# Layer 0 recurrence: three merged 64x128 groups of 192 moving columns per chunk, 128-row stacked output and state products, sample output from the old state

**Profiler page.** The page is one execution under the profiler, slowest core; times in us unless marked ns, Lnnn a source line. Parts: engine busy times, 40 slices in busy tenths (PEclk is TensorE's granted clock), DMA queues, the critical chain, the costliest instruction groups (busy, mean ns, idle before and its releaser), DMA issues.

```text
span 1414.4 us, 29672 instructions
## 1 busy us (share of the span) xinstructions
PE 1081.6 (76%) x12793; PEld 635.1 (45%) x12793; DVE 469.6 (33%) x1233; ACT 256.9 (18%) x672; POOL 127.4 (9%) x176
## 2 busy tenths in 40 slices
PE   7999999987676666766667899989766657567674
PEld 4577899653323333333324565655323323233332
DVE  3636566552221212212122562444212212122123
ACT  4223333301101011010112241111111101111012
POOL 4000399100000000000001010100000000000000
PEclk9999999989889888878798898998988978889788
DMA  9532500699999999999999266489999999999994
GB/s 337 166 104 70 125 4 4 204 426 427 426 429 428 429 428 428 430 428 429 427 426 304 67 157 231 143 334 388 427 428 428 428 428 430 429 427 429 428 427 203
DMA packets 80908, 463.51 MB, mean 328 GB/s; under 512 B 24530, under 2 KB 43228, under 8 KB 55804
## 3 DMA queue, kind: packets, MB, share of 16 engines
q1 hardware_dynamic: 79180, 456.01, 79.6%
q0 software_dynamic: 1648, 6.33, 1.7%
HBM read 455.73 MB, written 6.59 MB: 327 GB/s over the span
## 4 chain that ended last, share of the span: by engine, by line
DMA 45%; PE 45%; DVE 6%; issue 2%; ACT 1%; SPq 1%; POOL 0%; POOLq 0%; DVEq 0%; ACTq 0%
DMA slot<-in_exp_w_up 42%; PE bank L825 8%; PE bank L1357 7%; PE bank L1349 5%; PE bank L1145 5%; PE bank L1364 4%; DMA slot<-in_exp_w_down 3%; PE bank L1214 2%; PE bank L1037 2%; PE bank L1028 1%; PE bank L869 1%; PE bank L883 1%; SPq L396 1%; PE bank L795 1%; PE bank L964 1%
## 5 line engine op out<-in xcount | busy, mean ns | idle before, releaser
L1357 PE MATMUL bank<-slot,arena 128*32 128x256 f32 x3968 | 306.5, 435 | 221.3 <-DMA slot<-in_exp_w_up 220.2
L1357 PEld LDWEIGHTS bank<-slot,arena 128*32 128x32 f32 x3968 | 131.3, 123 | 374.2 <-issue 176.4
L1555 ACT COPY arena<-bank 32x256 f32<-32x256 f32 x252 | 91.6, 364 | 634.9 <-PE bank L1364 632.7
L1349 PE MATMUL bank<-h,arena 128*32 128x256 f32 x1536 | 140.5, 518 | 20.1 <-DVE arena L1928 20.1
L1932 DVE STREAM_TRANSPOSE arena<-bank 128x256 f32<-128x256 f32 x64 | 28.8, 450 | 344.7 <-PE bank L1349 344.6
L1364 PE MATMUL bank<-slot,arena 128*32 128x256 f32 x1984 | 120.9, 385 | 4.9 <-DMA slot<-in_exp_w_down 4.9
L1349 PEld LDWEIGHTS bank<-h,arena 128*32 128x32 f32 x1536 | 66.6, 150 | 87.9 <-issue 50.4
L1416 PE MATMUL bank<-arena 128*128 128x512 f32 x128 | 70.9, 640 | 33.3 <-ACT arena L1555 22.7
L631 POOL TENSOR_SCALAR arena<-arena 128x1 f32<-128x1 f32 (+2 forms) x18 | 4.6, 255 | 1018.4 <-ACT h L1532 978.7
L1364 PEld LDWEIGHTS bank<-slot,arena 128*32 128x32 f32 x1984 | 65.3, 112 | 51.1 <-issue 7.7
L2326 DVE TENSOR_TENSOR x<-bank,x 128x512 f32<-128x512 f32 x64 | 44.1, 691 | 125.3 <-PE bank L1416 125.0
(11 more groups left out here) (419 smaller groups left out, 1250.7 us busy)
## 6 DMA issues: line engine op xcount, KB each, us to landing
slot<-in_exp_w_up SPq DMA_DIRECT2D x124, 2048.0 KB, 21.5
slot<-in_exp_w_down SPq DMA_DIRECT2D x62, 2048.0 KB, 17.0
slot<-in_w_out SPq DMA_DIRECT2D x4, 2048.0 KB, 8.7
arena<-in_exp_w_up SPq DMA_DIRECT2D x4, 2048.0 KB, 23.6
slot<-in_w_in SPq DMA_DIRECT2D x3, 2048.0 KB, 9.6
slot<-in_w_in SPq DMA_DIRECT2D x4, 1536.0 KB, 7.3
slot<-in_w_in SPq DMA_DIRECT2D x5, 1024.0 KB, 7.3
slot<-in_cache_mem_k SPq DMA_DIRECT2D x4, 1024.0 KB, 12.3
```

The costliest lines, as they stand in the source:

```text
L1349: last = pe.matmul(ps[0][strip * CAP:(strip + 1) * CAP, 0:DW], G[:, t, :], h[:, t, strip * DW:(strip + 1) * DW], start=(t == 0), stop=(t = ...
L1357: last = pe.matmul(ps[bank][strip * CAP:(strip + 1) * CAP, 0:2 * FW], xs[par][:, k, :], up_cols(wup[slot_j], k, strip), start=(k == 0), st ...
L1555: last = act.copy(Y4[CAP * j:CAP * (j + 1), DW * u:DW * (u + 1)], ps[6 + j % 2][CAP * u:CAP * (u + 1), 0:DW])
```

**Starting point.**

| what | value |
|---|---|
| time, median of 3 (lowest to highest) | 1411.93 us (1410.62 to 1415.37) |
| the profiled execution: its own time, span in the trace | 1416.21 us, 1414.4 us |
| mean granted TensorE clock | 0.885 |
| busy: TensorE, VectorE, ScalarE, GpSimd | 76%, 33%, 18%, 9% |
| DMA moved, mean rate | 463.51 MB, 328 GB/s |
| chain that ended last, by engine | DMA 45%, TensorE 45%, VectorE 6% |
| of it, waits for the experts' first weights (in_exp_w_up) | 42% |
| of it, products of the recurrence (L1145) | 5% |

**Computes.**

```python
def step(S, inp):
    r_t, k_t, v_t, kk_t, b_t, d_t = inp
    sa = jnp.einsum('bhij,bhj->bhi', S, -kk_t)
    S = S * d_t[:, :, None, :] + sa[..., None] * b_t[:, :, None, :] + v_t[..., None] * k_t[:, :, None, :]
    return S, jnp.einsum('bhij,bhj->bhi', S, r_t)
...
S_fin, y = lax.scan(step, S0.astype(f32), tuple(seq_major(t) for t in (r4, k4, v4, kk, kk * a4, d4)))
...
    rows = lax.map(run_block, (hf[row_tok].reshape(n_blocks, MOE_BLOCK, D), block_expert))
```

**Patch.** Per chunk, six rounds of 64x64 products (NT, Bn, Kn, MT, PT, QT) become three groups G0, G1, G2: the stationary operand holds the two keys of a head side by side (64 rows, 128 columns, made by ScalarE copies), the moving one holds three operands of 64 columns. VectorE masks 128 of the 192 result columns of each head pair, ScalarE copies the other 64. The output and state products (Y and Z) take both inputs stacked in 128 rows. The second of the two products in RHS becomes a round of its own (MV) whose result VectorE adds. VectorE forms N's two masked copies in one instruction. The samples' output is worked out from the old state and two dot products, so that both row sums come ahead of the rank-one updates; GpSimd works in quarters, its scratch lies in h and no longer in a weight buffer, and two of its gate operations become twelve small ScalarE ones. SyncE stores the prompt's state, then waits for GpSimd's last update, and stores the samples' state. The second chunk of the output weights is loaded without waiting for the samples.

```diff
-ROUNDS = {"N": "dve", "NT": "dve", "Bn": "act", "Kn": "act", "Vn": "act", "X2": "act", "X2T": "act", "MT": "dve", "U1": "dve",
-          "X4": "act", "X4T": "act", "PT": "dve", "U2": "dve", "RHS": "act", "X8T": "act", "QT": "dve", "U3": "dve",
+ROUNDS = {"N": "dve", "G0": "dve", "G1": "dve", "G2": "dve", "Vn": "act", "X2": "act", "X2T": "act", "MV": "act", "U1": "dve",
+          "X4": "act", "X4T": "act", "U2": "dve", "RHS": "dve", "X8T": "act", "U3": "dve",
           "W1": "act", "S0": "act", "H1": "dve", "H2": "dve", "H3": "dve", "Z": "dve", "Y": "act"}
 
 
 def weave():
 
-    early = ["N", "NT", "Bn", "Kn", "Vn", "X2", "X2T", "MT", "U1", "X4", "X4T", "PT", "U2", "X8T", "QT", "U3", "RHS"]
-    steady = [(0, "W1"), (1, "N"), (1, "NT"), (0, "S0"), (1, "Bn"), (1, "Kn"), (0, "H1"), (1, "X2"), (1, "X2T"), (0, "H2"), (1, "Vn"), (1, "MT"),
-              (0, "H3"), (1, "U1"), (1, "X4"), (1, "X4T"), (0, "Z"), (1, "PT"), (1, "U2"), (1, "X8T"), (0, "Y"), (1, "QT"), (1, "U3"), (1, "RHS")]
-    kept = ("Bn", "Kn", "PT", "QT")
+    early = ["N", "G0", "G1", "G2", "Vn", "X2", "X2T", "MV", "X4", "X4T", "U1", "X8T", "U2", "U3", "RHS", "W1"]
+    steady = [(1, "N"), (1, "G0"), (1, "G1"), (0, "S0"), (1, "G2"), (1, "Vn"), (0, "H1"), (1, "X2"), (1, "X2T"), (0, "H2"), (1, "X4"), (1, "X4T"),
+              (1, "U1"), (0, "H3"), (1, "X8T"), (1, "U2"), (0, "Z"), (1, "MV"), (1, "U3"), (0, "Y"), (1, "RHS"), (1, "W1")]
     seq = [(0, n) for n in early]
     for c in range(NCH - 1):
-        seq += [(c + d, n) for d, n in steady if not (c + d == NCH - 1 and n in kept)]
-    return seq + [(NCH - 1, n) for n in ("W1", "Bn", "S0", "Kn", "H1", "PT", "H2", "QT", "H3", "Z", "Y")]
+        seq += [(c + d, n) for d, n in steady]
+    return seq + [(NCH - 1, n) for n in ("S0", "H1", "H2", "H3", "Z", "Y")]
...
+        QUART = 16
+        Dq = [h[0:DROWS, n, :].rearrange("p (i j) -> p i j", i=QUART) for n in range(3)]
...
+        cUa, cUb, cMV, cZout = (k3(mflat[:, a:a + PAIRS * C], PAIRS) for a in (0, PAIRS * C, 3 * T + 6 * TS * PAIRS, 8 * T))
...
-                        sp.wait_ge(s["dec_sum"], 4)
-                        sp.wait_ge(s["qn_ps"], 3)
+                        sp.wait_ge(s["c_act"], c_at(NCH - 2, "Y", 1))
                     load_chunk(lambda b: [k3(b[:, 0:KT * w], KT)], [A["w_out"][l].rearrange("(k p) n -> p k n", p=128)[:, :, c0:c0 + w]])
                     if (l, n) == (1, 0):
                         sp.wait_ge(s["g_ps"], 10)
@@ -507,10 +513,14 @@
                 sp.dma_start(br[:, 0:4], A["router_bg"][l:l + 1, :].broadcast_to([128, 4])).then_inc(s["router_w"], 16)
                 sp.dma_start(br[:, 4:36], A["router_be"][l:l + 1, :].broadcast_to([128, 32])).then_inc(s["router_w"], 16)
                 if l == 0:
+                    sp.wait_ge(s["t_act"], T_STATE_OUT + 1)
+                    for u in range(2):
+                        sp.dma_start(O["prompt_rwkv_S"][0, 0].rearrange("(q u) i j -> u i q j", u=2)[u], cZout[64 * u:64 * u + 64, :, :]).then_inc(s["rw_stored"], 16)
+
+                if l == 0:
+                    sp.wait_ge(s["dec_half"], 12)
                     for u in range(2):
                         sp.dma_start(state(O["sample_rwkv_S"])[u], wch[2][sample_rows[u], :]).then_inc(s["dec_out"], 16)
-
-                if l == 0:
...
-                for half in range(2):
-                    pieces(half, Dt, S, lambda i: row(3), ALU.mult).then_inc(s["dec_half"], 1)
-                pool.wait_ge(s["dec_half"], 2)
-                link(pieces(0, DS, S, lambda i: row(5), ALU.mult))
-                link(pieces(1, DS, S, lambda i: row(5), ALU.mult))
-                for half in range(2):
-                    pool.wait_ge(s["dec_sum"], half + 1)
-                    link(pieces(half, Dt, lambda i: row(4), lambda i: col(Dsa, i), ALU.mult))
-                    link(pieces(half, DS, S, P_, ALU.subtract))
-                    link(pieces(half, Dt, lambda i: row(1), lambda i: col(Dv[:, 2, :], i), ALU.mult))
-                    pieces(half, DS, S, P_, ALU.add).then_inc(s["dec_half"], 1)
-                    pool.wait_ge(s["dec_half"], 2 * half + 3)
-                    pieces(half, Dt, S, lambda i: row(0), ALU.mult).then_inc(s["dec_half"], 1)
-
-                pool.wait_ge(s["t_dve"], T_SCALED)
-                pool.wait_ge(s["pj_out"], 45)
-                link(pool.tensor_tensor(vld, vld, vec(V_LB), ALU.add))
-                link(pool.tensor_tensor(vld, vld, vg, ALU.mult))
-                pool.tensor_tensor(vg, vg, vec(V_LG), ALU.mult).then_inc(s["gated"], 1)
-                pool.wait_ge(s["gated"], 1)
-                pool.wait_ge(s["t_dve"], 7)
-                pool.tensor_tensor(yc[:, :, EARLY], yc[:, :, EARLY], vg[:, :, EARLY], ALU.mult).then_inc(s["e_gate"], 1)
-
-                pool.wait_ge(s["t_act"], T_STATE_OUT + 1)
-                for u in range(2):
-                    pool.dma_start(O["prompt_rwkv_S"][0, 0].rearrange("(q u) i j -> u i q j", u=2)[u], cZout[64 * u:64 * u + 64, :, :]).then_inc(s["out_stored"], 16)
+                for quarter in range(4):
+                    if quarter > 1:
+                        pool.wait_ge(s["dec_sum"], 2 * quarter - 2)
+                    pieces(quarter, part(2 * quarter), S, row(3), ALU.mult).then_inc(s["dec_half"], 1)
+                    pool.wait_ge(s["dec_half"], 2 * quarter + 1)
+                    link(pieces(quarter, S, S, row(5), ALU.mult))
+                    if quarter > 0:
+                        pool.wait_ge(s["dec_sum"], 2 * quarter - 1)
+                    pieces(quarter, part(2 * quarter + 1), S, row(0), ALU.mult).then_inc(s["dec_half"], 1)
+
+                pool.wait_ge(s["lb_in"], 1)
+                pool.tensor_tensor(vld, vld, vg, ALU.mult).then_inc(s["gated"], 1)
+                pool.wait_ge(s["dec_sum"], 8)
+                pool.wait_ge(s["dec_half"], 8)
+                for quarter in range(4):
+                    link(pieces(quarter, part(quarter), row(4), col(Dsa), ALU.mult))
+                    link(pieces(quarter, S, S, part(quarter), ALU.subtract))
+                    link(pieces(quarter, part(quarter), row(1), col(Dv[:, 2, :]), ALU.mult))
+                    pieces(quarter, S, S, part(quarter), ALU.add).then_inc(s["dec_half"], 1)
+                    pool.wait_ge(s["dec_half"], 9 + quarter)
+                    if quarter == 1:
+                        pool.wait_ge(s["lg_in"], 1)
+                        pool.wait_ge(s["t_dve"], 7)
+                        pool.tensor_tensor(yc[:, :, EARLY], yc[:, :, EARLY], vg[:, :, EARLY], ALU.mult).then_inc(s["e_gate"], 1)
...
+                def own(b, lt, rh):
+
+                    for hf, q, u in HEADS:
+                        last[hf] = pe.matmul(ps[b + hf][side(u), C * q:C * (q + 1)], lt(u, 3 * hf + q), rh(u, 3 * hf + q), start=True, stop=True)
+
+                def by_side(b, lt, rh, qs=range(PAIRS), w=C, rows=lambda u: slice(0, 128)):
+
+                    for n, q in enumerate(qs):
+                        for u in range(2):
+                            last[u] = pe.matmul(ps[b + u][rows(u), w * n:w * (n + 1)], lt(u, q), rh(u, q), start=True, stop=True)
+
+                last = [None, None]
+
+                def rows_out(b, lt, rh, lt2, rh2):
+
+                    for hf, q, u in HEADS:
+                        pe.matmul(ps[b + hf][side(u), C * q:C * (q + 1)], lt(u, 3 * hf + q), rh(u, 3 * hf + q), start=(q == 0), stop=False, skip_group_check=True)
+                    for hf, q, u in HEADS:
+                        last[hf] = pe.matmul(ps[b + hf][side(u), C * q:C * (q + 1)], lt2(u, 3 * hf + q), rh2(u, 3 * hf + q), start=False, stop=True,
+                                             skip_group_check=True)
...
-                    group(c, name, *{
-                        "N": ((cA, cB),), "NT": ((cB, cA),), "Bn": ((cB, lamI[c]),), "Kn": ((cK, lamI[c]),), "Vn": ((cV, I6),),
-                        "X2": ((N, NT),), "X2T": ((NT, N),), "MT": ((cK, cA),), "U1": ((X2T, Ua),),
-                        "X4": ((X2T, X2),), "X4T": ((X2, X2T),), "PT": ((cB, cR),), "U2": ((X4T, Ub),),
-                        "X8T": ((X4, X4T),), "QT": ((cK, cR),), "U3": ((X2T, Ua),), "W1": ((No, Ub),),
-                        "RHS": ((cA, Z), (N, Vn)), "S0": ((Ub, X4T),), "H1": ((X2, X4),), "H2": ((X2, X2T),), "H3": ((X2, X4T),),
-                        "Y": ((Z, cR), (X2T, NT), (Vn, QT)), "Z": ((Bn, X2T), (Kn, Vn))}[name])
+                    if name == "G0":
+                        pe.wait_ge(s["c_kb"], c + 1)
+                        pe.wait_ge(s["c_lam"], c + 1)
+                    b = ready(c, name)
+                    if name in GS:
+                        g = GS.index(name)
+                        by_side(b, mine(KB), three, qs=range(2 * g, 2 * g + 2), w=3 * C)
+                    elif name == "Vn":
+                        by_side(b, cV, eye, rows=lambda u: side(1 - u))
+                    elif name == "MV":
+                        own(b, MT, lambda u, q: XV[u][side(1 - u), q, :])
```

(154 more changed lines are left out.)

52 lines of the change are left out of this document (29 added, 23 removed).

**Outcome.** The edit hardly moved the run time (+0.23%).

The changed kernel takes 1417.73 us (median of 20 runs, 1413.21 to 1420.11) against 1413.65 us before (20 runs, 1410.62 to 1417.21). The ratio is 1.0023, 95% interval 1.0015 to 1.0031: slower, by some 3 to 4 us, where about 9 us less was forecast. The profiled execution has a span of 1416.7 us and took 1418.28 us; that of before had 1414.4 us.

A forecast was written before the change was run, and what follows sets the result against it. TensorE's issue of small products paces the recurrence, then the weight stream bounds. TensorE's 8 to 16 us saving, less 3 us, ends the recurrence about 9 us earlier; the stream starts near 260 instead of 268 us: 1403 us, between 1395 and 1410.

The forecast's parts named there:

- what sets the end: After the recurrence: the saturated weight stream sets the end, so only its start counts, held back 9.7 us by the samples' store.
- the smaller of two shifts: Recurrence ending about 9 us earlier, stream starting near 260 instead of 268 us: alike, and all of the smaller arrives.
- the way to the other side: Strongest case against: wide groups don't overlap and GpSimd's last updates hold the store; stream 1 us later, time 1413 us.
- the updates that hold the store from behind a second wait: End of recurrence, half of the contrary case: GpSimd's last updates, behind its second wait, hold the store and the weights.
- wide groups that don't overlap: TensorE's recurrence, half of the contrary case: row halves of 192-column products don't run together, 161 ns each instead of half.
- Slower: Whole kernel: the change makes it slower, chance 0.06, against 0.81 for faster by over 0.3% and 0.13 for within 0.3%.
- GpSimd ends near 250 us: GpSimd in the recurrence: from 167 us some 71 us of work with two waits between, ending near 250 us.
- the weights start at 268 us in the kernel before: Start of the weight stream: 268 us before the change, near 260 us after it, with 9.7 us for the store.
- TensorE saves 8 to 16 us: TensorE's recurrence: 23.6 us of small products go, wide products add 8 to 15 us, leaving 8 to 16 us saved.
- 3 us are given back and 9 arrive: Recurrence: VectorE's masks and sums, evictions and the last chunk's latency take back 3 us; it ends about 9 us earlier.

**Why the prediction was wrong.**

**The main cause.** The kernel is slower because the store of the samples' new state goes out later, 266.93 instead of 264.43 us, and the experts' weights, which land in that state's buffer, start 3.0 us later (278.01 instead of 275.01 us). The store waited for GpSimd's last rank-one update; half of these updates stood behind a gate multiplication that had itself waited 8.5 us for VectorE's squares of the first 128 tokens' output. With that one multiplication moved to VectorE the weights started at 273.56 us and the kernel took 1409.71 us, 0.9987 of the kernel before (0.9974 to 0.9999); with all the updates left out it took 1410.66 us, 0.9981, no better within the intervals. Layer 1's first load came 473.1 to 473.6 us behind the first load of expert weights in seven traces, with that load anywhere from 267 to 281 us; in the eighth, where one load could go ahead of the mixer's output, it came 472.5 us behind the second. Against the kernel before, the start of layer 1's loads in the trace and the median time stand in the same order in all seven:

| kernel | layer 1's first load, us | time, us |
|---|---|---|
| merged groups, gate on VectorE, row sums over 4 of 64 columns | -7.8 | -5.8 |
| kernel before with the samples' store moved ahead | -7.7 | -3.8 |
| kernel before, row sums over 4 of 64 columns | -4.0 | -3.1 |
| changed kernel without GpSimd's updates | -2.5 | -2.7 |
| changed kernel, gate multiplication on VectorE | -1.5 | -1.8 |
| changed kernel | +2.7 | +3.3 |
| merged groups with the samples' step of before | +6.4 | +7.9 |

The times are worked out from the ratios, each load is from a single trace. Why the second and the first row gain less time than their loads moved stays open.

**Right: what sets the end.** The forecast said that the recurrence counts only by way of the start of the weight stream, that the stream is full from there on, and that the smaller of two shifts, of the recurrence and of the stream's start, arrives. So it was: the output projection started 3.6 us earlier and this brought nothing. Of the way to the other side that it named, one half happened, the updates that hold the store from behind a second wait: the stream started 3.0 us later, where 1 us was named. The other half, wide groups that don't overlap, did not happen. "Slower" had been given a chance of 0.06, which was far too small.

**Wrong: GpSimd ends near 250 us.** It ended at 266.9. This is the step that failed where it decides the sign. The forecast put 71 us of work and two waits behind 167 us. From 168.2 us on the trace has 19.7 us of waits (6.1 for the sums in three places, 5.1 for the last sums, 8.5 for the squares) and 79 us of work and gaps. The squares came at 242 us, late in a recurrence that ended at 254.3 and not near 250 us, and 23 us of updates were still to be done then. With this wait alone taken away the time lay 1.8 us under the kernel before and not 3.3 us above it, so the step turns a gain into the loss, though a gain much smaller than the 9 us forecast.

**Wrong: the weights start at 268 us in the kernel before.** The 9.7 us wait for the store was added to the recurrence's end at 258.7 us. Between them SyncE issues five small loads for the router and the norm, 5.8 us, so the store went out at 264.4 and the weights started at 275.0. Both ends of the difference were misplaced: forecast 260 against 268, measured 278 against 275.

**Right: TensorE saves 8 to 16 us.** The eight groups of small products per chunk that go were priced at 23.6 us, and the trace has the small records at 30.4 ns as before. The 96 wide records cost 94 ns each where they follow one another, 9.0 us. That is 14.6 us net, an estimate from these prices. The 94 ns, against an estimated 161 ns alone (192 of the 512 columns that a record of the output projection does in 429 ns), say that the two row halves ran largely together. By the Trainium skill, TensorEngine Tiling (Array Packing), section Key Properties, different tiles can load and multiply in parallel; the trace agrees.

**Wrong: 3 us are given back and 9 arrive.** From its first product to its end the recurrence shrank by 3.5 us in the profiled execution and by 2.0 us in the one with the gate moved, so 11 to 13 us of TensorE's 14.6 were given back. The term that was mis-sized is VectorE. Between 180 and 200 us it is busy 18.98 us instead of 14.43. Along the chain that ended last, TensorE's part of the recurrence fell from 71.7 to 52.4 us and VectorE's rose from 18.1 to 32.1 us: its wide masks, two dot products of 1.1 us each over 64 columns, the two additions that start a chunk's inverse (2.5 us for the second chunk), and evictions that TensorE's other products covered before. The sums of the samples' rows have 7.4 us of it and had 6.9 before. With them cut to a sixteenth on both sides, in the kernel before and in the merged one with the gate moved, the merged groups are worth 4.9 us, no more. Putting the old samples' step back on the merged groups made it worse, 1419.78 us, as the recurrence then ended at 263.2 us.

**What to carry to other kernels.**

Before pricing an engine's saving, follow the queue that starts the next bound stage, instruction by instruction: here one store, ahead of a load that reuses its buffer, outweighed 14.6 us of saved products, and moving that store alone took the old kernel to 0.9973. Work that is off the path but in front of such a store must not wait for something that comes late in the stage. When a change merges products, add up the other engines' busy time in windows of the stage before believing that the saving arrives: an engine that had 14 of 20 us before had 19 afterwards, and took over the chain.

**What the runs showed of the hardware that was not expected.**

TensorE's granted clock was 1.00 in all windows of 6 us between 162 and 264 us in the three kernels with the old groups (the kernel before, with its store moved ahead, with its sums cut), and fell in three of the five traces with merged ones. With the gate multiplication moved to VectorE (stretch, its length, busy us and instructions of TensorE, weight loads, VectorE, ScalarE, GpSimd, then clock, DMA share, GB/s):

```profile
180.00:186.00 6.00, 3.88 (x73) 2.97 (x69) 5.71 (x10) 0.54 (x2) 4.43 (x5) 0.94 0.01 3
186.00:192.00 6.00, 5.77 (x130) 5.20 (x128) 4.46 (x9) 4.14 (x14) 1.33 (x2) 0.77 0.01 3
```

The changed kernel's own trace:

```profile
180.00:186.00 6.00, 4.08 (x76) 3.31 (x72) 5.69 (x12) 1.07 (x4) 3.88 (x4) 1.00 0.00 0
186.00:192.00 6.00, 5.58 (x172) 5.16 (x168) 5.75 (x9) 4.78 (x17) 3.15 (x3) 1.00 0.02 5
```

In both, TensorE had just waited for VectorE, 1.9 us at the longest, and it was busy 3.9 and 4.1 of 6 us; one fell partly to the 1.2 GHz level and issued 130 records where the other issued 172, and the other stayed at 2.4 GHz. Without GpSimd's updates the same two windows had 0.88 and 0.84. With the old samples' step on the merged groups windows went down to 0.72 and 0.58, each behind one in which TensorE had waited (4.42 and 3.07 us busy of 6). Every fall stood in or behind such a stretch of waiting. The changed kernel's own trace kept its clock through two of them, at 180 us and at 246 us (3.82 us busy of 6); why stays open.

VectorE and GpSimd slowed each other at the end of the changed recurrence. VectorE has a multiplication and an addition of 128x768 behind the last state. In the kernel before with GpSimd idle (start, duration, operation):

```profile
254.79 0.96 DVE L2149 TENSOR_TENSOR arena<-arena 128x768 f32<-128x768 f32 x1
255.78 0.96 DVE L2150 TENSOR_TENSOR mixedT<-arena,slot 128x768 f32<-128x768 f32 x1
```

In the changed kernel, with GpSimd's updates beside them:

```profile
250.85 1.95 DVE L2273 TENSOR_TENSOR arena<-arena 128x768 f32<-128x768 f32 x1
252.83 1.91 DVE L2274 TENSOR_TENSOR mixedT<-arena,slot 128x768 f32<-128x768 f32 x1
```

They take twice as long, and GpSimd's last pair of pieces takes 4.09 us instead of 2.50. With GpSimd's updates left out of the changed kernel the two took 0.96 us each again, so it was the updates that slowed them. The same holds for the pair of additions that starts the last chunk's inverse: 2.06 us in the changed kernel, 1.12 us without the updates. The pair before it took 1.12 us in a pause of GpSimd in the changed kernel and 5.63 us with the old samples' step beside it. The Trainium skill, GPSIMD Engine Reference, section Specifications, says that GpSimd's interfaces to the on-chip memory are shared with VectorE and contended by its instructions with two inputs there; both inputs of these two lie there, and the trace agrees.
